# Output projection and second norm of a decoder layer on eight cores: w_o product tile by tile in its second half, squares summed by token, three of eight multiplies on GpSimd

## The chip, the cores and the metric

The kernel runs on the eight cores of one Trainium2 chip. Each core takes 256 of the 2048 prompt tokens and one of the eight sample sequences (4 tokens), so a core has 260 token columns, and runs the same program. The metric is the device time of the slowest core in microseconds. Nothing is exchanged between cores in the part described here.

## The reference, cut to what matters

One layer: a mixer (gated DeltaNet and sliding-window attention) whose outputs are concatenated, and then, for each token,

```
mix = concat([o_a, o_b]) @ w_o                       # 1024 x 1024
x   = x + gate_m * rmsnorm(mix, g_post_mix)          # the first norm
h   = rmsnorm(x, g_pre_ffn) * (1 + scale_f) + shift_f   # the second norm
y   = square(relu(h @ w_up)) @ w_down                # 1024 -> 4096 -> 1024
x   = x + gate_f * rmsnorm(y, g_post_ffn)            # the third norm
rmsnorm(x, w) = x * rsqrt(mean(x * x) + 1e-6) * w
```

Everything is float32. A large product is made in three passes of a faster format: each operand is split into a high part and a low part (hi x hi, hi x lo, lo x hi), so that every 128 x 128 block of weights costs three matmuls.

## The kernel before, in words

Data lie turned: the 1024 features are eight tiles (index d, or kk where they are the contracted side) of 128 partitions, and the 260 tokens are the columns. PSUM has eight banks, and product tile d is gathered in bank d, columns 0 to 259. Each engine has its own written-out program in `out_and_mlp`; the order on an engine is the order of that program, and engines meet at semaphores.

The w_o product (L2419 and after, by `three_pass`, L93) runs kk outside and d inside: 8 x 8 x 3 = 192 matmuls, and all eight banks are finished in the last round of kk, 0.36 us apart at full clock. ScalarE (L2508, L2510) and VectorE (L2607, L2609) make the splits that it needs. After kk 3 a semaphore (`s_oq`) tells SyncE to load the gate weights (L2367) into space of the stage before.

For the first norm ScalarE squares each bank (`square`, L2505), and VectorE evicts it times the gate column in two pieces, 256 prompt and 4 sample columns (`gated`, L2570 and L2571). TensorE sums the squares over the features with a matmul of ones for each tile (`sum_squares`, L2388), eight sums gathered in four strips of 32 partitions of bank 0. VectorE copies the row of sums to SBUF (L2575), TensorE turns it into one value by token, on the partitions (`turn_meansq`, L2394, six passes), VectorE scales it and adds eps (L2577, L2578), GpSimd takes the power -1/2 (L2553), TensorE spreads it over all partitions again (`spread_rrms`, L2416), and VectorE copies it out (L2580). Then VectorE multiplies tile d by it (L2598, in `normed`) and adds it to x_mid (L2618), alternating over the eight tiles: 16 operations.

For the second norm ScalarE squares each x_mid tile (L2505) and makes a scaled copy of it (L2521). The same chain follows: eight sums, row copy, turn, mean, power, spread, copy. The prompt tiles are then multiplied (L2626), shifted and split (L2529 on ScalarE, L2637 on VectorE), and the up projection starts with tile 0. The sample columns go the same way in single instructions (L2621 to L2632). While the first norm's multiplies run, TensorE makes three of four `gate_group` products (L2403, 16 passes each); the fourth runs after the second spread. ScalarE copies the groups' rows out (L2501).

The up projection (32 pieces) and the down projection (32 pieces) are products of the same three-pass form, 24 matmuls a piece, with weights loaded by SyncE and split by ScalarE (L2497) and VectorE (L2565). During the down projection finished banks are squared and evicted beside it, and their sums are put into TensorE's stream in pairs. The third norm ends with `normed` again: multiply (L2598) and add (L2657), and TensorE turns each tile back (L2485) for the output.

Of the kernel before, what the change touches and what calls it, by code (L numbers as in the profile page):

```python
# [70 lines left out]
class Mem:  # L71
# [11 lines left out]
    def sem(self, name):  # L83
        self.sems.append(self.nc.alloc_semaphore(name=name))
        return self.sems[-1]
# [2201 lines left out]
def out_and_mlp(nc, io, k):  # L2287


    with ExitStack() as ctx:  # L2290
# [38 lines left out]
        s_t, s_x1 = sem("normed_step"), sem("x_mid_done")  # L2329
# [19 lines left out]
        with nc.Block() as block:  # L2349
# [31 lines left out]
            def _(pe):  # L2381
# [7 lines left out]

                def turn_meansq(which):  # L2390

                    pe.wait_ge(s_row0, which + 1)
                    for i, (at, n) in enumerate(TILES):
                        last = mm(ps[0:n, 0, OW + i:OW + i + 1], mean[:, at:at + n], k["pick"][:, 0:1], start=True, stop=True)  # L2394
                    last.then_inc(s_col, 1)
# [23 lines left out]
                for kk in range(KD):  # L2419
                    pe.wait_ge(s_ol, kk + 1)  # L2420
                    pe.wait_ge(s_wol, kk + 1)
                    for d in range(KD):
                        at = slice(d * P, (d + 1) * P)
                        last = three_pass(nc, ps[:, d, 0:OW], wohi[:, kk, at], wolo[:, kk, at], ahi[:, kk], alo[:, kk], kk == 0, kk == KD - 1)
                        if kk == KD - 1:
                            last.then_inc(s_o, 1)
                    if kk == KD // 2 - 1:
                        last.then_inc(s_oq, 1)
                for which in range(2):
                    if which == 0:  # L2430
                        pe.wait_ge(s_cp, 1)
                    else:
                        pe.wait_ge(s_rr, 1)
                    for d in range(KD):
                        last = sum_squares(which, d)
                    last.then_inc(s_sum, 1)
                    turn_meansq(which)
                    spread_rrms(which)
                    if which == 0:
                        pe.wait_ge(s_cp, KD)  # L2440
                        for g in range(LG - 1):
                            gate_group(g)
                    else:
                        gate_group(LG - 1)
# [45 lines left out]
            def _(act):  # L2490
# [36 lines left out]
                for d in range(KD):  # L2527
                    act.wait_ge(s_t, KD + d + 1)
                    a.activation(ahi[:, d, 0:OWN], mix[:, d, 0:OWN], ACT.Identity, bias=k["mshift"][:, 1, d, 0:1]).then_inc(s_ah, 1)  # L2529
# [19 lines left out]
            @block.gpsimd  # L2549
            def _(pool):  # L2550
                for which in range(3):
                    pool.wait_ge(s_ms, which + 1)
                    nc.gpsimd.tensor_tensor(rt[:], ms[:], k["nhalf"][:, 0:NO + 1], ALU.pow).then_inc(s_rt, 1)  # L2553
                pool.wait_ge(k["states_stored"], 64)

            @block.vector
            def _(dve):
# [15 lines left out]
                def meansq(which):  # L2573
                    dve.wait_ge(s_sum, which + 1)
                    v.tensor_copy(mean[:], ps[:, 0, 0:OW]).then_inc(s_row0, 1)  # L2575
# [18 lines left out]
                def normed(count, then):  # L2594

                    for d in range(KD + 1):
                        if d < KD:
                            v.tensor_tensor(mix[:, d], mix[:, d], rr[:], ALU.mult).then_inc(s_t, 1)  # L2598
                        if d > 0:
                            dve.wait_ge(s_t, count + d)  # L2600
                            then(d - 1)
# [55 lines left out]
                normed(2 * KD, lambda d: v.tensor_tensor(mix[:, d], mix[:, d], x1[:, d], ALU.add).then_inc(s_y, 1))  # L2657
# [112 lines left out]
```

## Time and profile before

| | |
|---|---|
| median of 3 runs | 862.1 us (858.39 to 908.93) |
| the profiled execution's own time | 856.78 us |
| its span (slowest core, core 0) | 855.0 us; the eight cores 838.5 to 855.0 |
| mean granted TensorE clock, core 0 | 0.914 |
| busy, core 0 | PE 769.0, PEld 700.5, DVE 475.9, ACT 410.8, POOL 202.4 us |

The profile shows one execution on the slowest core. PE is TensorE's matmuls, PEld its weight loads, DVE VectorE, ACT ScalarE, POOL GpSimd; a granted clock of 1.0 is 2.4 GHz and of 0.5 is 1.2 GHz. A plain float32 matmul shows as two passes. The tile `w_o_raw` is also the space of the norms' working tiles (`mix`, `sq`), so these appear under that name.

### The profile page before, as it was taken

How to read it: one execution, taken by the hardware profiler on the slowest of the kernel's cores; microseconds unless marked ns; L12 is line 12 of the kernel's file. 1: busy time of each engine (PE TensorE's matmuls, PEld its weight loads, DVE VectorE, ACT ScalarE, POOL GpSimd, SP SyncE). 2: the span in 40 equal slices, each digit the busy share in tenths (PEclk: the TensorE clock that was granted, in tenths of full speed). 3: DMA queues.
4: the chain of work that ended last, by engine and by line, in shares of the span. 5: the costliest groups of instructions: out<-in, count | busy, mean ns of one | idle time of the engine just before them, and what ended most of it. 6: DMA issues, size and time to landing. Idle time of an engine off the chain costs nothing. (4 is left out here: it accounts for less than half of the span.)

```text
span 855.0 us, 20245 instructions; the slowest of 8 cores (838.5 to 855.0 us)
## 1 busy us (share of the span) xinstructions
PE 769.0 (90%) x8146; PEld 700.5 (82%) x8146; DVE 475.9 (56%) x1173; ACT 410.8 (48%) x973; POOL 202.4 (24%) x404
## 2 busy tenths in 40 slices
PE   3837999999999999999999986996979999999996
PEld 1436988989898989989899984755949999999994
DVE  2145654656475666756686315645467666654443
ACT  2166563745637374656455233536345555533331
POOL 3003566565454455535004000000000000000000
PEclk9558899999999999999899987998878888899997
DMA  8765626152423404012354017576623554555521
GB/s 263 235 156 141 162 53 168 42 133 53 105 68 80 117 15 81 12 25 68 83 138 92 5 33 227 158 220 183 203 83 103 178 165 151 186 176 179 183 65 50
DMA packets 146927, 103.38 MB, mean 121 GB/s; under 512 B 48941, under 2 KB 135258, under 8 KB 146834
## 3 DMA queue, kind: packets, MB, share of 16 engines
q1 hardware_dynamic: 146834, 102.09, 43.3%
q8 instruction: 65, 1.06, 0.5%
q14 instruction: 28, 0.23, 0.1%
HBM read 94.54 MB, written 7.39 MB: 119 GB/s over the span
## 5 line engine op out<-in xcount | busy, mean ns | idle before, releaser
L95 PE MATMUL proj_ps<-h_hi,w_in_hi 128*128 128x260 f32 (+1 forms) x640 | 193.2, 302 | 12.3 <-DVE h_lo L1260 11.7
L96 PE MATMUL proj_ps<-h_lo,w_in_hi 128*128 128x260 f32 (+1 forms) x640 | 185.3, 290 | 0.0
L97 PE MATMUL proj_ps<-h_hi,w_in_lo 128*128 128x260 f32 (+1 forms) x640 | 184.8, 289 | 0.0
L1087 DVE SCALAR_TENSOR_TENSOR chunk_convolved<-proj_ps,taps,chunk_convolved 128x256 f32<-128x256 f32 x204 | 98.6, 483 | 115.8 <-ACT chunk_convolved L891 96.1
L95 PEld LDWEIGHTS proj_ps<-h_hi,w_in_hi 128*128 128x128 f32 x640 | 125.0, 195 | 17.7 <-issue 14.6
L96 PEld LDWEIGHTS proj_ps<-h_lo,w_in_hi 128*128 128x128 f32 x640 | 124.9, 195 | 0.0
L97 PEld LDWEIGHTS proj_ps<-h_hi,w_in_lo 128*128 128x128 f32 x640 | 124.8, 195 | 0.0
L2565 DVE TENSOR_TENSOR w_lo<-w_raw,w_hi 128x1024 fp32r<-128x1024 f32 x64 | 78.3, 1225 | 54.6 <-ACT w_hi L2497 54.5
L2497 ACT CAST w_hi<-w_raw 128x1024 fp32r<-128x1024 f32 x64 | 66.4, 1040 | 43.0 <-PE out_ps L97 43.0
L891 ACT ACTIVATE chunk_convolved<-proj_ps,taps 128x256 f32<-128x256 f32 x68 | 32.2, 474 | 107.5 <-PE proj_ps L97 107.1
L95 PE MATMUL out_ps<-mixed_then_h_hi,w_hi 128*128 128x260 f32 x256 | 78.1, 305 | 0.9 <-DVE mixed_then_h_lo L2637 0.9
L96 PE MATMUL out_ps<-mixed_then_h_lo,w_hi 128*128 128x260 f32 x256 | 77.4, 303 | 0.0
L97 PE MATMUL out_ps<-mixed_then_h_hi,w_lo 128*128 128x260 f32 x256 | 77.4, 302 | 0.0
L95 PE MATMUL out_ps<-u_hi,w_hi 128*128 128x260 f32 x256 | 72.7, 284 | 0.0
L97 PE MATMUL out_ps<-u_hi,w_lo 128*128 128x260 f32 x256 | 72.3, 283 | 0.0
L96 PE MATMUL out_ps<-u_lo,w_hi 128*128 128x260 f32 x256 | 72.2, 282 | 0.0
L2553 POOL TENSOR_TENSOR rrms_by_token<-meansq_by_token,nhalf 128x3 f32<-128x3 f32 x3 | 2.6, 850 | 253.7 <-DVE meansq_by_token L2578 253.7
L95 PEld LDWEIGHTS out_ps<-mixed_then_h_hi,w_hi 128*128 128x128 f32 x256 | 55.1, 215 | 1.8 <-issue 1.8
L96 PEld LDWEIGHTS out_ps<-mixed_then_h_lo,w_hi 128*128 128x128 f32 x256 | 55.3, 216 | 0.0
L97 PEld LDWEIGHTS out_ps<-mixed_then_h_hi,w_lo 128*128 128x128 f32 x256 | 55.2, 216 | 0.0
L95 PEld LDWEIGHTS out_ps<-u_hi,w_hi 128*128 128x128 f32 x256 | 48.2, 188 | 1.3 <-issue 1.3
L97 PEld LDWEIGHTS out_ps<-u_hi,w_lo 128*128 128x128 f32 x256 | 48.2, 188 | 0.0
(508 smaller groups left out, 1690.8 us busy)
## 6 DMA issues: line engine op xcount, KB each, us to landing
w_raw<-in_w_up SPq DMA_DIRECT2D x16, 1024.0 KB, 5.5
w_raw<-in_w_down SPq DMA_DIRECT2D x16, 1024.0 KB, 5.2
w_in_raw<-in_w_in SPq DMA_DIRECT2D x22, 512.0 KB, 4.5
p_w_ada_cols<-in_w_ada SPq DMA_DIRECT2D x4, 2048.0 KB, 16.7
w_ada_cols<-in_w_ada SPq DMA_DIRECT2D x8, 1024.0 KB, 5.8
oT<-in_x_prompt SPq DMA_DIRECT2D x14, 512.0 KB, 5.3
x_turned<-in_x_turned SPq DMA_DIRECT2D x28, 256.0 KB, 4.5
w_in_raw<-in_w_ada SPq DMA_DIRECT2D x8, 512.0 KB, 5.3
```

The costliest lines, as they stand in the source:

```text
L95: nc.tensor.matmul(out, whi, mhi, start=first, stop=False)
L96: nc.tensor.matmul(out, whi, mlo, start=False, stop=False)
L97: return nc.tensor.matmul(out, wlo, mhi, start=False, stop=last)
L891: ins = a.activation(yb[:, q], src[:, 1:1 + OWN], ACT.Copy, scale=k["taps"][:, c:c + 1])
L1087: v.scalar_tensor_tensor(yb[:, q], pp[:, q, t + 1:t + 1 + OWN], k["taps"][:, t * CC + c:t * CC + c + 1], yb[:, q], ALU.mult, ALU.add).then ...
L2497: a.copy(whi[:, n % RING], raw_piece(n)).then_inc(s_wh, 1)
L2553: nc.gpsimd.tensor_tensor(rt[:], ms[:], k["nhalf"][:, 0:NO + 1], ALU.pow).then_inc(s_rt, 1)
L2565: v.tensor_tensor(wlo[:, n % RING], raw_piece(n), whi[:, n % RING].bitcast(F32), ALU.subtract).then_inc(s_wl, 1)
```

## The change

In the second half of the w_o product (kk 4 to 7) the loops are exchanged: tile d is finished over kk 4 to 7 before the next begins. From tile 2 on, the square sum of tile d-2 is issued behind tile d's matmuls, and the last two behind them all. The second norm's squares are summed by a new helper, `sum_by_token`: the squares are the stationary operand and a single column of ones is moved, for three groups of tokens, gathered over the eight tiles straight into one value by token; the row copy and the turn of that norm are gone. The first gate group runs after the first spread, the second and third behind the token sums of tiles 1 and 5, the fourth after the second spread. In the first and third norm GpSimd multiplies tiles 1, 4 and 7 by the spread values, and VectorE the other five.

```diff
--- before.py
+++ after.py
@@ -2326,7 +2326,8 @@
         s_row0, s_col = sem("meansq_row_done"), sem("meansq_turned")
         s_gm, s_gr, s_gt, s_gc = sem("gate_summed"), sem("gate_rows_read"), sem("gate_turned"), sem("gate_step")
         s_ms, s_rt, s_rs, s_rr = sem("meansq_done"), sem("rrms_done"), sem("rrms_spread"), sem("rrms_read")
-        s_t, s_x1 = sem("normed_step"), sem("x_mid_done")
+        s_t, s_tp, s_x1 = sem("normed_step"), sem("normed_by_pool"), sem("x_mid_done")
+        POOLED = len(range(1, KD, 3))
         s_h, s_hs, s_ah, s_al = sem("h2_done"), sem("h2_row_step"), sem("h2_hi_split"), sem("h2_lo_split")
         s_wr = [sem(f"w_loaded_{q}") for q in range(RING)]
         s_wh, s_wl, s_pm = sem("w_hi_split"), sem("w_lo_split"), sem("piece_done")
@@ -2387,9 +2388,17 @@
                     at = B32 * (d % 4)
                     return mm(ps[at:at + B32, 0, 0:OW], k["ones"][:, 0:B32], sq[:, d, :], start=(d < 4), stop=(d >= 4), skip_group_check=True)
 
+                def sum_by_token(which, d):
+
+                    pe.wait_ge(s_sq, which * KD + d + 1)
+                    for i, (at, n) in enumerate(TILES):
+                        last = mm(ps[0:n, 0, OW + i:OW + i + 1], sq[:, d, at:at + n], k["ones"][:, 0:1], start=(d == 0 and i == 0), stop=(d == KD - 1),
+                                  skip_group_check=True)
+                    return last
+
                 def turn_meansq(which):
 
-                    pe.wait_ge(s_row0, which + 1)
+                    pe.wait_ge(s_row0, (which + 1) // 2 + 1)
                     for i, (at, n) in enumerate(TILES):
                         last = mm(ps[0:n, 0, OW + i:OW + i + 1], mean[:, at:at + n], k["pick"][:, 0:1], start=True, stop=True)
                     last.then_inc(s_col, 1)
@@ -2416,32 +2425,40 @@
                         last = mm(ps[:, 0, at:at + n], rt[0:n, i:i + 1].broadcast_to([n, P]), k["ident"][0:n, 0:n], start=True, stop=True)
                     last.then_inc(s_rs, 1)
 
-                for kk in range(KD):
+                def product(d, kk):
+                    at = slice(d * P, (d + 1) * P)
+                    return three_pass(nc, ps[:, d, 0:OW], wohi[:, kk, at], wolo[:, kk, at], ahi[:, kk], alo[:, kk], kk == 0, kk == KD - 1)
+
+                for kk in range(KD // 2):
                     pe.wait_ge(s_ol, kk + 1)
                     pe.wait_ge(s_wol, kk + 1)
                     for d in range(KD):
-                        at = slice(d * P, (d + 1) * P)
-                        last = three_pass(nc, ps[:, d, 0:OW], wohi[:, kk, at], wolo[:, kk, at], ahi[:, kk], alo[:, kk], kk == 0, kk == KD - 1)
-                        if kk == KD - 1:
-                            last.then_inc(s_o, 1)
-                    if kk == KD // 2 - 1:
-                        last.then_inc(s_oq, 1)
-                for which in range(2):
-                    if which == 0:
+                        last = product(d, kk)
+                last.then_inc(s_oq, 1)
+                for d in range(KD):
+                    for kk in range(KD // 2, KD):
+                        if d == 0:
+                            pe.wait_ge(s_ol, kk + 1)
+                            pe.wait_ge(s_wol, kk + 1)
+                        last = product(d, kk)
+                    last.then_inc(s_o, 1)
+                    if d >= 2:
                         pe.wait_ge(s_cp, 1)
-                    else:
-                        pe.wait_ge(s_rr, 1)
-                    for d in range(KD):
-                        last = sum_squares(which, d)
-                    last.then_inc(s_sum, 1)
-                    turn_meansq(which)
-                    spread_rrms(which)
-                    if which == 0:
-                        pe.wait_ge(s_cp, KD)
-                        for g in range(LG - 1):
-                            gate_group(g)
-                    else:
-                        gate_group(LG - 1)
+                        sum_squares(0, d - 2)
+                sum_squares(0, KD - 2)
+                sum_squares(0, KD - 1).then_inc(s_sum, 1)
+                turn_meansq(0)
+                spread_rrms(0)
+                pe.wait_ge(s_cp, KD)
+                gate_group(0)
+                pe.wait_ge(s_rr, 1)
+                for d in range(KD):
+                    last = sum_by_token(1, d)
+                    if d % 4 == 1:
+                        gate_group(1 + d // 4)
+                last.then_inc(s_col, 1)
+                spread_rrms(1)
+                gate_group(LG - 1)
 
                 def piece(n, bank, moving_hi, moving_lo, first, stop, ready=None):
                     pe.wait_ge(s_wl, n + 1)
@@ -2525,7 +2542,7 @@
                 act.wait_ge(s_hs, 3)
                 a.copy(ahi[:, :, OWN:], mix[:, :, OWN:]).then_inc(s_ah, 1)
                 for d in range(KD):
-                    act.wait_ge(s_t, KD + d + 1)
+                    act.wait_ge(s_t, KD - POOLED + d + 1)
                     a.activation(ahi[:, d, 0:OWN], mix[:, d, 0:OWN], ACT.Identity, bias=k["mshift"][:, 1, d, 0:1]).then_inc(s_ah, 1)
                 act.wait_ge(s_gm, LG)
                 gate_rows(LG - 1)
@@ -2551,6 +2568,11 @@
                 for which in range(3):
                     pool.wait_ge(s_ms, which + 1)
                     nc.gpsimd.tensor_tensor(rt[:], ms[:], k["nhalf"][:, 0:NO + 1], ALU.pow).then_inc(s_rt, 1)
+                    if which != 1:
+                        pool.wait_ge(s_rr, which + 1)
+                        pool.wait_ge(s_cp, KD if which == 0 else 2 * KD)
+                        for d in range(1, KD, 3):
+                            nc.gpsimd.tensor_tensor(mix[:, d], mix[:, d], rr[:], ALU.mult).then_inc(s_tp, 1)
                 pool.wait_ge(k["states_stored"], 64)
 
             @block.vector
@@ -2571,8 +2593,9 @@
                     v.tensor_scalar(mix[:, d, OWN:], ps[:, d, OWN:OW], k["gate_col"][:, f, d, 1:2], None, ALU.mult).then_inc(s_cp, 1)
 
                 def meansq(which):
-                    dve.wait_ge(s_sum, which + 1)
-                    v.tensor_copy(mean[:], ps[:, 0, 0:OW]).then_inc(s_row0, 1)
+                    if which != 1:
+                        dve.wait_ge(s_sum, (which + 1) // 2 + 1)
+                        v.tensor_copy(mean[:], ps[:, 0, 0:OW]).then_inc(s_row0, 1)
                     dve.wait_ge(s_col, which + 1)
                     v.tensor_scalar(ms[:, 0:NO], ps[:, 0, OW:OW + NO], 1.0 / D, EPS, ALU.mult, ALU.add)
                     v.tensor_scalar(ms[0:NS, NO:], ps[0:NS, 0, OW + NO:OW + NO + 1], 1.0 / D, EPS, ALU.mult, ALU.add).then_inc(s_ms, 1)
@@ -2591,13 +2614,16 @@
                                         op).then_inc(s_gc, 1)
                     dve.wait_ge(s_gc, 3)
 
-                def normed(count, then):
+                def normed(which, then):
 
                     for d in range(KD + 1):
-                        if d < KD:
+                        if d < KD and d % 3 != 1:
                             v.tensor_tensor(mix[:, d], mix[:, d], rr[:], ALU.mult).then_inc(s_t, 1)
                         if d > 0:
-                            dve.wait_ge(s_t, count + d)
+                            if (d - 1) % 3 == 1:
+                                dve.wait_ge(s_tp, which * POOLED + (d - 1) // 3 + 1)
+                            else:
+                                dve.wait_ge(s_t, which * (KD + KD - POOLED) + d - (d + 1) // 3)
                             then(d - 1)
 
                 v.memset(ms[:], 1.0).then_inc(s_m0, 1)
@@ -2654,7 +2680,7 @@
                             gated(1, d, s_sq, 2 * KD + d + 1)
                 meansq(2)
                 dve.wait_ge(s_cp, 2 * KD)
-                normed(2 * KD, lambda d: v.tensor_tensor(mix[:, d], mix[:, d], x1[:, d], ALU.add).then_inc(s_y, 1))
+                normed(1, lambda d: v.tensor_tensor(mix[:, d], mix[:, d], x1[:, d], ALU.add).then_inc(s_y, 1))
                 for half, i in BY_DVE:
                     dve.wait_ge(s_yT, half + 1)
                     v.tensor_copy(*row_parts(half, i)).then_inc(s_rowv, 1)
```

## Rows read from the trace of the kernel before

**Rows 1.** Busy time by stretch; columns: PE, PEld, DVE, ACT, POOL, granted clock, DMA.
```profile
625.40:628.00 2.60, 2.60 (x29) 1.22 (x32) 2.46 (x7) 0.83 (x3) 0.00 (x0) 0.50 0.08 24
...
630.00:632.00 2.00, 1.92 (x21) 0.76 (x14) 1.68 (x6) 2.00 (x7) 0.00 (x0) 0.95 0.00 0
...
636.00:639.00 3.00, 2.30 (x22) 1.03 (x21) 2.19 (x9) 1.10 (x4) 0.00 (x0) 0.67 0.00 0
639.00:642.00 3.00, 2.78 (x12) 2.79 (x12) 3.00 (x10) 2.21 (x5) 0.00 (x0) 0.50 0.00 0
644.00:700.00 56.00, 56.00 (x434) 56.00 (x433) 37.02 (x55) 29.99 (x53) 0.00 (x0) 0.85 0.51 151
```

**Rows 2.** Chain of waits from product to norms; columns: start, us, engine, tile, line.
```profile
617.12 0.48 DVE w_o_raw L2570
...
621.38 0.34 DVE square_sum_rows L2575
621.77 0.74 PE out_ps L2394 x6
...
623.73 1.75 PE out_ps L2416 x6
...
625.96 0.77 DVE w_o_raw L2598 x2
...
634.52 0.16 DVE meansq_by_token L2577
...
844.36 0.77 DVE w_o_raw L2598 x2
...
849.20 0.35 DVE w_o_raw L2657
```

**Rows 3.** Timeline of TensorE, 618 to 636 us; columns: start, us, operation, idle.
```profile
618.75 0.28 PE L97 MATMUL out_ps<-mixed_then_h_hi,w_o_parts 128*128 128x260 f32 x1
618.97 1.17 PE L2388 MATMUL out_ps<-w_o_raw,ones 128*32 128x260 f32 x16
...
625.39 5.15 PE L2403 MATMUL out_ps<-w_gate,scT 128*32 128x256 f32 x48
...
635.72 1.02 PE L2416 MATMUL out_ps<-ident,rrms_by_token 128*128 128x128 f32 x6 [1.24 <-POOL rrms_by_token L2553]
```

**Rows 4.** Timeline at the end of the down projection.
```profile
838.26 0.28 PE L97 MATMUL out_ps<-u_hi,w_lo 128*128 128x260 f32 x1
...
839.00 0.48 DVE L2570 TENSOR_SCALAR w_o_raw<-out_ps,gate_col 128x256 f32<-128x256 f32 x1 [2.27 <-ACT w_o_raw L2505]
...
839.68 0.43 DVE L2575 COPY square_sum_rows<-out_ps 128x260 f32<-128x260 f32 x1
```

**Rows 5.** Timeline of TensorE around a pair of sums inside the down projection.
```profile
778.45 0.28 PE L97 MATMUL out_ps<-u_hi,w_lo 128*128 128x260 f32 x1
778.66 0.63 PE L2388 MATMUL out_ps<-w_o_raw,ones 128*32 128x260 f32 x4
779.23 0.40 PE L95 MATMUL out_ps<-u_hi,w_hi 128*128 128x260 f32 x1
```

**Rows 6.** Timeline of ScalarE in the first norm.
```profile
627.17 0.42 ACT L2505 ACTIVATE w_o_raw<-x_mid 128x260 f32<-128x260 f32 x1 [7.71 <-DVE x_mid L2618]
...
627.90 0.40 ACT L2505 ACTIVATE w_o_raw<-x_mid 128x260 f32<-128x260 f32 x1
```

**Rows 7.** GpSimd's groups by form: busy us, mean ns of one, idle before.
```profile
L1289 POOL TENSOR_TENSOR x_turned<-x_turned,x_rrms_rows 128x512 f32<-128x512 f32 x28 | 35.3, 1293 | 21.8 <-ACT x_rrms_rows L935 20.1 <-DMA x_turned<-in_x_turned 1.7
...
L1327 POOL TENSOR_TENSOR blocks_XT<-blocks_XT,block_products 64x64 f32<-64x64 f32 x8 | 2.5, 311 | 0.6
```

**Rows 8.** Line 1102 on VectorE, duration min/median/max in ns.
```profile
L1102 DVE SCALAR_TENSOR_TENSOR kv<-chunk_tanh,chunk_convolved x72: 414/415/1403, 73.3 to 474.5; 128x256 f32<-128x256 f32 x72
```

**Rows 9.** Timeline of VectorE, 145 to 149 us.
```profile
145.81 1.40 DVE L1102 SCALAR_TENSOR_TENSOR kv<-chunk_tanh,chunk_convolved 128x256 f32<-128x256 f32 x1
```

**Rows 10.** Timeline of GpSimd, 144 to 149 us.
```profile
145.65 2.70 POOL L1289 TENSOR_TENSOR x_turned<-x_turned,x_rrms_rows 128x512 f32<-128x512 f32 x2 [1.71 <-DMA x_turned<-in_x_turned]
```

## The prediction

> **What bounds the kernel now.** I read the busy time by stretch first. In the up projection, 644 to 700 us, TensorE is busy for 56.00 of 56.00 us [rows 1]: there the time is TensorE's, and the change touches nothing in it. What the change can move is the stretch in front, from the end of the w_o product to the first matmul of the up projection, and the last norm behind the down projection. So I read the chain of waits there [rows 2]. It hops between engines: VectorE's evictions (617.12 to 621.38), the copy of the sums' row, the six turning products on TensorE (0.74), the power on GpSimd, the spreading products (1.75), the first multiply (625.96), then the x_mid steps, and the same once more (token sums read at 634.52). No engine is full; every step is a latency on the path, so each microsecond added or taken there shows in the total. After this stretch nothing absorbs it, since TensorE has no idle time to give back.
>
> The sum is made against the profiled execution: 856.8 us, of which 855.0 are its span. The median of the three runs shown is 862.1, 5.3 above it, and I add that at the end.
>
> **Step 1, product by tile.** The last product starts at 618.75 and the copy of the sums' row, which needs the last eviction, starts at 621.38 by the chain, 621.3 when I walk back from its queue [rows 2, 3]: 2.6 us. The eight square sums are issued in 1.17 us from 618.97 [rows 3] and are over long before: VectorE's evictions bind, not the sums. In the new order tile d is complete every 1.5 us, so seven of eight evictions lie beside the product. What is left is the form that the down projection already has at its end: last product 838.26, last eviction 839.00, copy 839.68 [rows 4], 1.42 us. Gain 2.6 - 1.4 = 1.2.
> The price: after tiles 2 to 6 a square sum now sits between two products of the stream (the sum behind tile 7 sits after the last product, where it costs nothing, as it runs while ScalarE squares). The only such place in the trace is a pair of sums in the down projection: product 778.45, sums 778.66, next product 779.23 [rows 5]. Without them the next product would start 0.12 later; with them 0.78, so 0.66 is lost, and the first weight load after it costs 0.1 more (that matmul takes 0.40 where its neighbour takes 0.28): 0.76. The two sums of the pair start together, in different column groups, so one sum alone takes as long. Five of these are 3.8 us. Step 1 together: 3.8 - 1.2 = **+2.6**.
> Below, the price is bounded by the passes alone, without the gaps around them: their 0.63 [rows 5] less the 0.14 by which the last one runs beside the next product, 0.49, so 2.5 - 1.2 = +1.3; above, 0.85 each if the clock is granted at 0.85 as in the up projection [rows 1], +3.1. I take the measured place.
> The Trainium skill (TensorE: Matmul & The Clock Gate, Step-by-step: what each phase is for) says that the queue pulls a weight load ahead of running matmuls. By that rule only the streaming would be paid and the step would be +1.3. The gaps of 0.21 before and 0.31 after the pair speak against it here.
> The waits that the product now has in tile 0 (for the splits of kk 4 to 7) cost nothing: ScalarE and VectorE are idle for many microseconds ahead of the evictions, so those splits are long done. The gate weights' DMAs and the SP queue keep their signal after kk 3.
>
> **Step 2, second norm's squares by token.** It removes the row copy and the turn: from the last sum to 634.52 the old path has the copy at 0.44, the turn at 0.74 and their gaps, about 1.4 us. It adds, for each tile, three matmuls with the squares as weights and one moving column: the form of the turn, six passes, 0.74 alone at full clock [rows 2], about 0.65 back to back. Eight of them are 5.2 us of TensorE where the eight old sums were two passes each. And two of the four gate groups now stand between them, behind tiles 1 and 5. Three groups took 5.15 us at the 1.2 GHz level [rows 1, 3]: 1.72 each, 0.86 at 2.4 GHz. Before, they ran while TensorE had nothing to do; now tiles 2 and 6 queue behind them.
> What sets the end is the clock. It stood at 0.50 from 625.4 on and came back at 630 behind the unbroken three gate groups [rows 1]; it fell again (0.67, then 0.50) behind the turn and the spread. The new order has no unbroken run like that: one group, then narrow products, one group, narrow products. I take 1.2 GHz for all of it. The spread takes 1.75 at that level and 1.02 at the other [rows 2, 3], a ratio of 1.7, so a token sum is 0.65 x 1.7 = 1.15 (bounds 1.0 and 1.3).
> From the first multiply on (old: 625.96): first square ready at 1.3; then 8 x 1.15 + 2 x 1.72 = 12.6, plus 0.2 to read: 14.1. Old: 634.52 - 625.96 = 8.6. **+5.5** (bounds +4.3 and +6.7). The squares themselves come every 0.73 us from ScalarE [rows 6], faster than TensorE takes them. The second spread then runs at 1.2 GHz too: 1.75 for 1.02, **+0.7** (or 0).
>
> **Step 3, GpSimd multiplies three of eight.** VectorE has 13 operations left of 16, at 0.34 each. A GpSimd product of 128x260 is in no row: 128x512 takes 1.29, 64x64 0.31 [rows 7], so 0.31 + (260-64) x 0.98/448 = 0.74. But the two engines do not run beside one another in such operations. Line 1102 on VectorE, which reads two SBUF tensors, takes 415 ns and once 1403 [rows 8]: at 145.81, where GpSimd had begun a product at 145.65 [rows 9, 10]. It waited 0.99 us, until that product's 1.29 were nearly over. So GpSimd holds VectorE for about 0.14 less than its own duration, here 0.6. Three of them are 1.8, against 3 x 0.34 = 1.0 saved, and VectorE waits at tile 1 besides. In the first norm this is hidden: TensorE is later anyway. In the last norm it is on the path: multiplies and adds from 844.36 to 849.55 [rows 2], 5.2; new 13 x 0.34 + 1.8 = 6.2: **+1.0**. Without the exclusion -1.0; these are the bounds.
> The Trainium skill (SBUF — State Buffer, Who interferes with whom) states that a VectorE instruction with two SBUF inputs and a GpSimd instruction that reads SBUF exclude each other for a whole instruction. By it this term is +1.0, and the trace's 1403 ns agrees.
>
> **Sum.** 2.6 + 5.5 + 0.7 + 1.0 = +9.8 us: 866.6 for the profiled execution, 871.9 as a median.
>
> **Rivals.**
> Rival A, the clock stays or comes back to 2.4 GHz in the token sums. For it: one gate group and the spread are dense enough to lift it on some cores. Against: they are short. Then eight sums and two groups are 8 x 0.65 + 2 x 0.86 = 6.9, and x_mid's last tile, late by GpSimd's hold, ends 7.2 after the first multiply; with the group behind tile 5 the read comes at about 9.1, +0.5. Sum 2.6 + 0.5 + 0 + 1.0 = +4.1: 866.2.
> Rival B, not slower: GpSimd truly runs beside VectorE, in the two norms. Its place is the x_mid chain and the last chain. The last gives -1.0; at full clock the read after the token sums comes at 8.4 instead of 8.6, -0.2; the sums in the product at streaming cost +1.3. Together 0.1: 862.2. It decides if VectorE's operations keep 0.42 us beside a GpSimd product and that product stays under 0.8. Against it stands the 1403 ns.
> Rival C, slower by more than 2%, 17 us: a TensorE that has been at 1.2 GHz for the whole stretch also starts the up projection so and stays there longer. Now it holds 0.50 from 639 to 642 [rows 1], at the front of the up projection. Every microsecond more of that loses half of one; 12 more lose 6, and with every bound at its high end (3.1 + 6.7 + 0.7 + 1.2 = 11.7) the sum is +17.7: 879.8. It decides from 11 us on. Against it: the dense products of the up projection have brought the clock back every time.
>
> **How the numbers follow.** Forecast 0.53 (871.9; its own range 866.5 to 876.5), rival A 0.25 (866.2), rival B 0.13 (862.2), rival C 0.04 (879.8), 0.05 for a median disturbed by what is not the kernel. The range 860 to 877 holds the first three with their bounds. 2% is 17 us, about what a measurement of this kernel tells from no change; forecast, A and B all lie inside it: faster 0.01, within 0.94, slower 0.05.
>
> **What would show it.** Step 1: the product's tiles in the new trace 1.4 us apart for tiles 0 to 2 and 0.7 to 0.8 more with each sum; last product to copy 1.4 us. If the sums cost under 0.25 each, step 1 is a gain and I am wrong there. Step 2: granted clock 0.50 between the gate groups; token sums 1.1 us apart; 14 us from first multiply to the token read (9 in rival A). Step 3: GpSimd's six products at 0.7 to 1.1 us, a VectorE operation beside each lengthened to about 1; the last norm 6.2 us long. VectorE at 0.42 throughout would refute it.

## The result, and the profile after

The changed kernel takes 872.65 us in the median of four runs (869.15 to 899.67), against 861.82 for the kernel before. The ratio is 1.0111 with a 95% interval of 1.0073 to 1.0148: slower by 9.5 us (6 to 13), within the 2% band. The forecast was 871.9 and a loss of 9.8 us, the range 860 to 877. The ratio rests on comparable runs; two runs of these sets stood over 25 us higher, in the kernel before as in the changed one, and are left out of it.

The profiled execution took 869.56 us. Span and granted clock of its fastest and its slowest core:

```profile
core 0: 855.6 us, clock 0.932
...
core 4: 867.8 us, clock 0.913
```

I read the places in the order of the chain. VectorE's timeline first: the evictions of the w_o product (L2592), with the idle time before each.

```profile
615.98 0.48 DVE L2592 TENSOR_SCALAR w_o_raw<-out_ps,gate_col 128x256 f32<-128x256 f32 x1 [0.85 <-ACT w_o_raw L2522]
...
617.58 0.48 DVE L2592 TENSOR_SCALAR w_o_raw<-out_ps,gate_col 128x256 f32<-128x256 f32 x1 [0.98 <-ACT w_o_raw L2522]
...
620.06 0.48 DVE L2592 TENSOR_SCALAR w_o_raw<-out_ps,gate_col 128x256 f32<-128x256 f32 x1 [1.87 <-ACT w_o_raw L2522]
...
629.15 0.48 DVE L2592 TENSOR_SCALAR w_o_raw<-out_ps,gate_col 128x256 f32<-128x256 f32 x1 [1.57 <-ACT w_o_raw L2522]
...
629.84 0.43 DVE L2598 COPY square_sum_rows<-out_ps 128x260 f32<-128x260 f32 x1
```

Two early tiles come 1.60 us apart (615.98, 617.58). The eviction at 620.06 stands 2.48 us behind: from there on a square sum lies in every interval. The last is at 629.15, and the row copy follows at 629.84. The granted clock was 0.81 here (columns: stretch, busy PE, PEld, DVE, ACT, POOL, granted clock and DMA):

```profile
614.00:619.00 5.00, 5.00 (x35) 4.35 (x34) 1.84 (x6) 1.16 (x3) 0.00 (x0) 0.81 0.85 213
```

So at this clock a sum adds 2.48 - 1.60 = 0.88 us. Here is TensorE around one sum, at the full clock again, and at the end of the product:

```profile
626.23 0.28 PE L97 MATMUL out_ps<-mixed_then_h_hi,w_o_parts 128*128 128x260 f32 x1
626.44 0.62 PE L2389 MATMUL out_ps<-w_o_raw,ones 128*32 128x260 f32 x2
627.00 0.39 PE L95 MATMUL out_ps<-mixed_then_h_hi,w_o_parts 128*128 128x260 f32 x1
...
628.42 0.28 PE L97 MATMUL out_ps<-mixed_then_h_hi,w_o_parts 128*128 128x260 f32 x1
628.63 1.17 PE L2389 MATMUL out_ps<-w_o_raw,ones 128*32 128x260 f32 x6
```

From the product at 626.23 to the next product at 627.00 there are 0.77 us instead of 0.12, one lone sum of two passes in between. At the end, the last product starts at 628.42 and the copy at 629.84: 1.42 us, the figure of [rows 4]. Before, it was 2.6 [rows 2, 3].

The chain of waits, from the first multiply of the first norm to the token read of the second:

```profile
633.80 0.44 DVE w_o_raw L2621
...
634.27 0.84 DVE x_mid L2644
635.11 0.88 DVE w_o_raw L2621
635.99 0.90 DVE x_mid L2644
...
637.38 1.11 PE out_ps L2395 x5
...
640.27 4.24 PE out_ps L2395 x23
644.51 1.78 PE out_ps L2412 x14
...
648.46 0.16 DVE meansq_by_token L2600
```

VectorE's second, third and fourth operations take 0.84, 0.88 and 0.90 (0.34 each along the chain before), and then TensorE has the path alone: token sums and gate groups without a gap from 637.38 to 648.43. From 633.80 to 648.46 are 14.7 us; before, 8.6 [rows 2]. The columns of the next view are stretch, busy PE, PEld, DVE, ACT, POOL, granted clock and DMA:

```profile
628.40:634.00 5.60, 3.85 (x37) 2.21 (x35) 1.88 (x7) 0.39 (x1) 1.00 (x2) 1.00 0.58 182
634.00:640.00 6.00, 4.04 (x36) 2.56 (x28) 5.93 (x14) 3.92 (x11) 2.58 (x3) 0.51 0.00 0
640.00:646.00 6.00, 6.00 (x44) 4.60 (x40) 0.15 (x1) 1.98 (x6) 0.00 (x0) 0.50 0.00 0
...
658.00:660.00 2.00, 2.00 (x19) 2.00 (x18) 1.41 (x3) 1.60 (x4) 0.00 (x0) 0.99 0.00 0
```

The granted clock goes to 0.50, the 1.2 GHz level, at 634 and stays there, while TensorE is busy for all 6.00 us of 640 to 646. It comes back only at 658, inside the up projection.

The third norm, all engines; GpSimd's line holds its three products:

```profile
855.59 2.73 POOL L2575 TENSOR_TENSOR w_o_raw<-w_o_raw,rrms 128x260 f32<-128x260 f32 x3 [1.62 <-DVE rrms L2603]
856.01 0.84 DVE L2683 TENSOR_TENSOR w_o_raw<-w_o_raw,x_mid 128x260 f32<-128x260 f32 x1
856.77 0.95 DVE L2621 TENSOR_TENSOR w_o_raw<-w_o_raw,rrms 128x260 f32<-128x260 f32 x1
...
857.65 0.95 DVE L2683 TENSOR_TENSOR w_o_raw<-w_o_raw,x_mid 128x260 f32<-128x260 f32 x1
858.53 0.41 DVE L2621 TENSOR_TENSOR w_o_raw<-w_o_raw,rrms 128x260 f32<-128x260 f32 x1
```

Three VectorE operations are at 0.84, 0.95 and 0.95 us while GpSimd works (855.59 to 858.32), and the next is at 0.41 again.

### The profile page after: what moved, and what is told of

It is laid out like the page before. It is cut to its first block and busy times, and to the rows that moved or that the text cites. A ratio compares the mean times of both kernels' runs of the same rounds, so it can differ in the third digit from the quotient of the medians.

```text
span 867.8 us, 20303 instructions; the slowest of 8 cores (855.6 to 867.8 us)
## 1 busy us (share of the span) xinstructions
PE 779.0 (90%) x8172; PEld 707.5 (82%) x8172; DVE 478.1 (55%) x1166; ACT 411.3 (47%) x973; POOL 207.6 (24%) x410
## 5 line engine op out<-in xcount | busy, mean ns | idle before, releaser
L95 PE MATMUL out_ps<-mixed_then_h_hi,w_hi 128*128 128x260 f32 x256 | 76.2, 298 | 0.6 <-DVE mixed_then_h_lo L2663 0.6
L97 PE MATMUL out_ps<-mixed_then_h_hi,w_lo 128*128 128x260 f32 x256 | 75.6, 295 | 0.0
L95 PEld LDWEIGHTS out_ps<-mixed_then_h_hi,w_hi 128*128 128x128 f32 x256 | 52.5, 205 | 1.5 <-issue 1.5
L97 PEld LDWEIGHTS out_ps<-mixed_then_h_hi,w_lo 128*128 128x128 f32 x256 | 52.7, 206 | 0.0
L96 PEld LDWEIGHTS out_ps<-mixed_then_h_lo,w_hi 128*128 128x128 f32 x256 | 52.7, 206 | 0.0
```

Source lines behind the costliest of these rows:

```text
L95: nc.tensor.matmul(out, whi, mhi, start=first, stop=False)
L96: nc.tensor.matmul(out, whi, mlo, start=False, stop=False)
L97: return nc.tensor.matmul(out, wlo, mhi, start=False, stop=last)
```

## The experiments

All started from the kernel before, except the changed kernel repeated, and each ratio is against runs of the kernel before on the same chip. The table gives the length of stages in us, as medians over the eight cores of one profiled execution each, from the start of the named instruction to the start of the next: first to last matmul of the w_o product; last product to first token read; token read to first copy of rrms; that copy to the second norm's token read; token read to the second copy of rrms; down projection; third copy of rrms to the end of the last add.

| kernel | product | to read | to rrms | to 2nd read | to 2nd rrms | down | last norm |
|---|---|---|---|---|---|---|---|
| before | 25.66 | 3.78 | 2.51 | 9.02 | 2.43 | 94.19 | 5.99 |
| changed | 29.69 | 2.67 | 2.25 | 15.12 | 2.97 | 95.03 | 6.58 |
| tile order, sums between | 28.29 | 2.67 | 2.25 | 9.02 | 2.25 | 94.19 | 5.99 |
| tile order, sums last | 24.54 | 2.67 | 2.25 | 9.02 | 2.25 | 94.18 | 5.99 |
| token sums, gates between | 25.92 | 3.69 | 2.97 | 14.35 | 2.97 | 94.63 | 5.99 |
| token sums, gates first | 24.47 | 3.78 | 2.25 | 11.30 | 2.97 | 94.19 | 5.99 |
| gates first, two wide products a sum | 24.54 | 3.78 | 2.25 | 14.25 | 4.30 | 94.18 | 5.98 |
| gates first, six wide products a sum | 24.55 | 3.78 | 2.25 | 14.69 | 2.87 | 94.19 | 5.99 |
| GpSimd multiplies | 24.61 | 3.78 | 2.25 | 10.21 | 2.97 | 94.19 | 6.58 |
| GpSimd only writes | 24.72 | 3.81 | 2.25 | 9.02 | 2.46 | 94.13 | 5.99 |
| GpSimd reads a scratch tile | 24.49 | 3.81 | 2.25 | 10.19 | 2.97 | 94.13 | 7.26 |
| all sums last | 24.64 | 2.67 | 2.25 | 9.02 | 2.25 | 91.88 | 5.98 |
| changed, once more | 28.85 | 2.67 | 2.61 | 15.11 | 2.97 | 94.19 | 6.58 |

The product's length also hangs on the granted clock (24.56 to 26.96 over the cores of the kernel before, where it was 0.81 for some), so step 1 is read from experiments that ran at the full clock.

**Tile order with the sums between the tiles** (the change's product loop alone):

```diff
-                for kk in range(KD):
+                for kk in range(KD // 2):
...
+                for d in range(KD):
+                    for kk in range(KD // 2, KD):
...
+                    if d >= 2:
+                        pe.wait_ge(s_cp, 1)
+                        sum_squares(0, d - 2)
+                sum_squares(0, KD - 2)
+                sum_squares(0, KD - 1).then_inc(s_sum, 1)
```

> Before, with the first part of the change alone: tile by tile over kk 4 to 7, a square sum behind each tile from tile 2 on. Theory (each lone sum costs TensorE 0.75 us between two products at full clock, 0.97 at the granted clock of 0.81; the last eviction no longer waits behind seven others): product about 4 us longer, last product to token read 2.7 us instead of 3.8, total +2.6 to +3.5 us over before. Rival (the product grew for another reason, such as gathering in one bank): the same here, but then e2 keeps it. Rival (the whole loss of the change is the clock in the second norm): here 0 or below.

**Tile order with all sums behind the product:**

```diff
-                    if d >= 2:
-                        pe.wait_ge(s_cp, 1)
-                        sum_squares(0, d - 2)
-                sum_squares(0, KD - 2)
-                sum_squares(0, KD - 1).then_inc(s_sum, 1)
+                pe.wait_ge(s_cp, 1)
+                for d in range(KD):
+                    last = sum_squares(0, d)
+                last.then_inc(s_sum, 1)
```

> As e1, but all eight square sums are issued behind the last product. Theory: the product takes its old time (about 25 us), seven sums run while ScalarE squares the last tile, last product to token read 2.7 us: total -1.1 us against before. Rival (tile order itself is slow): the product stays 4 us longer. Rival (eight sums behind the product queue up): product's old time, but last product to token read 3.3 us or more.

The ratios to the kernel before are 1.0018 (0.9983 to 1.0052) and 0.9972 (0.9912 to 1.0031); neither is clear of 1 by itself. The traces are: 28.29 against 24.54, so the five sums between tiles cost 3.75 us, 0.75 each, and tile order as such costs nothing (24.54, where the shortest product of the kernel before is 24.56). The last product to the token read is 2.67 in both, 1.11 less than before. The first expectation put a sum at 0.97 us for the granted clock of 0.81; the evictions above give 0.88. Timeline of TensorE with the sums between (a lone sum in each row):

```profile
619.09 0.63 PE L2388 MATMUL out_ps<-w_o_raw,ones 128*32 128x260 f32 x2
...
621.27 0.62 PE L2388 MATMUL out_ps<-w_o_raw,ones 128*32 128x260 f32 x2
```

Every 2.18 us one tile, 1.43 of them product. And with the sums last, all engines (product, the eight sums, VectorE's row copy):

```profile
631.15 0.28 PE L97 MATMUL out_ps<-mixed_then_h_hi,w_o_parts 128*128 128x260 f32 x1
631.36 1.17 PE L2388 MATMUL out_ps<-w_o_raw,ones 128*32 128x260 f32 x16
...
632.57 0.43 DVE L2582 COPY square_sum_rows<-out_ps 128x260 f32<-128x260 f32 x1
```

The eight sums start 0.21 us after the last product, are issued in 1.17, and the copy still comes at 1.42. The sums in the stream bought nothing.

**Token sums alone, with the gate groups between them as in the change:**

```diff
+                gate_group(0)
+                pe.wait_ge(s_rr, 1)
+                for d in range(KD):
+                    last = sum_by_token(1, d)
+                    if d % 4 == 1:
+                        gate_group(1 + d // 4)
+                last.then_inc(s_col, 1)
+                spread_rrms(1)
+                gate_group(LG - 1)
```

> Before, with the token sums alone, gate groups between them as in the change. Theory: first copy of rrms to the second norm's token read 15 us instead of 9.0 and granted clock 0.5 there for 20 us or more; the second spread 1.74 us instead of 1.0 to 1.7; total +6 to +6.7 us. Rival (the clock is low because GpSimd's hold strings x_mid out and TensorE waits for squares): without GpSimd's multiplies the clock comes back and the stretch is 9 to 10 us, +0.5 to +1.

14.35 us on all eight cores instead of 9.02, with the clock at 0.50 for 24 to 27 us: ratio 1.0101 (1.0032 to 1.0169). GpSimd's part of the change isn't in this kernel, so it does not cause the low clock. The rival falls. Against the changed kernel's 15.12, 0.77 us are left to GpSimd.

**The same with the three gate groups ahead of the token sums:**

```diff
+                for g in range(LG - 1):
+                    gate_group(g)
+                pe.wait_ge(s_rr, 1)
+                for d in range(KD):
+                    last = sum_by_token(1, d)
```

> As e3, but the three gate groups stand ahead of the token sums, in one piece as before. Theory (the clock comes back behind an unbroken run of gate groups, and one token sum takes 1.08 us at 1.2 GHz and 0.65 at 2.4 GHz): clock back to 1.0 about 5 us after the spread, token sums 0.56 to 0.65 us each, stretch about 10 us, total +1 us against before. Rival (narrow products take 1.1 us whatever the clock, or the clock drops again among them at once): stretch 13 us or more, total +4 us.

Half right. TensorE's three gate groups, the eight token sums and the second spread:

```profile
628.74 4.44 PE L2411 MATMUL out_ps<-w_gate,scT 128*32 128x256 f32 x48
633.11 6.99 PE L2394 MATMUL out_ps<-ones,w_o_raw 128*128 128x1 f32 x48
641.33 1.74 PE L2424 MATMUL out_ps<-ident,rrms_by_token 128*128 128x128 f32 x6 [1.23 <-POOL rrms_by_token L2560]
```

The clock did come back behind the gate groups, and then went down again in the middle of the token sums, on all eight cores. The columns of the next view are stretch, busy PE, granted clock and DMA:

```profile
632.00:635.50 3.50, 3.50 (x42) 0.98 0.02 6
635.50:641.00 5.50, 4.60 (x28) 0.50 0.00 0
```

By the starts of the sums, the first four take 0.66 us each and the last four 1.07, the rows of one token sum being 0.112 us apart at 2.4 GHz and 0.215 at 1.2 GHz. So the price of the level is seen inside one kernel. The stage is 11.30 us, not 10, and the ratio 1.0062 (1.0016 to 1.0108).

The fall at 635.5 came behind 3.50 us in which TensorE was busy for 3.50, with the end of the gate groups and then with token sums. The Trainium skill (TensorE: Matmul & The Clock Gate, Why this matters for your kernels) advises against idle gaps between matmul bursts; here there was no gap, and the clock went down. What is issued matters too.

**Wide products between the token sums**, their result unused:

```diff
+                    for i in range(2 if d < KD - 1 else 16):
+                        mm(ps[:, 7, 0:OW], whi[:, 0, i % KD], ahi[:, i % KD], start=True, stop=True)
```

> As e4, with wide products (260 columns, their result unused) put into TensorE's stream: two behind each of the first seven token sums and sixteen behind the last, where TensorE waits for GpSimd's power. Theory (the clock goes down because the token sums are narrow, and 1.08 us a sum is the price of the low level): granted clock stays 1.0 from the gate groups to the up projection, a token sum keeps its 0.66 us, the second spread takes 1.02 us instead of 1.74, and in spite of 14 products more (0.24 us for each sum) the stretch is no longer than e4's 11.3 us. Rival (the clock falls for another reason, such as the gaps before): it falls to 0.5 again among the sums, the stretch is 13 us or more.

The clock went down again on all eight cores; a sum and its two products take 0.89 us ahead of the fall and 1.50 behind it, and the stage is 14.25 us (ratio 1.0084, 1.0051 to 1.0117). The sixteen products behind the last sum then hold the second spread up: 4.30 us to the second copy of rrms. The point of the fall isn't the same everywhere: on core 2 the same stream kept 1.0 until the seventh sum, and its stage is 11.9 us. As far as this run goes, its rival may be right that the clock falls whatever is issued:

```profile
634.00:637.00 3.00, 3.00 (x31) 0.99 0.00 0
637.00:640.00 3.00, 3.00 (x17) 0.50 0.00 0
```

So the same with six behind each sum instead of two:

> As e10, with six wide products behind each of the first seven token sums instead of two (0.72 us at the full clock for each sum). Theory (a stream of mostly narrow matmuls lets the clock fall though TensorE has no gap, and wide ones hold it): granted clock stays 1.0 from the gate groups on, a token sum takes 0.66 us and the whole of a sum and its six products 1.4 us, second spread 1.02 us, stretch 12 to 13 us although it issues 28 products more than e10, which took 14.3. Rival (the clock falls at this place whatever is issued): it falls to 0.5 again, a sum and its six products take 2.4 us, the stretch is 18 us or more.

```profile
636.00:640.00 4.00, 4.00 (x40) 1.00 0.00 0
...
644.00:648.00 4.00, 4.00 (x36) 1.00 0.00 0
```

```profile
636.28 0.73 PE L2394 MATMUL out_ps<-ones,w_o_raw 128*128 128x1 f32 x6
...
648.59 0.92 PE L2424 MATMUL out_ps<-ident,rrms_by_token 128*128 128x128 f32 x6
```

Now the clock holds 1.0 through all eight token sums on every core, a sum takes 0.55 to 0.66 by the starts, sum and six products 1.37, and the second spread 0.92 instead of 1.74. So the place alone does not decide it; what TensorE is given there does. This is one execution of each of the two kernels. The stage is 14.69 us, longer than the 12 to 13 that I had expected: the first sum starts only 4.3 us after the copy of rrms, behind the gate groups, and the last one 9.7 us after the first; I had not counted the 4.3 in full. It is a measurement of the clock, not a gain.

**GpSimd's multiplies alone** (the change's `normed` and the three products on GpSimd):

```diff
+                        for d in range(1, KD, 3):
+                            nc.gpsimd.tensor_tensor(mix[:, d], mix[:, d], rr[:], ALU.mult).then_inc(s_tp, 1)
...
-                        if d < KD:
+                        if d < KD and d % 3 != 1:
```

> Before, with GpSimd's three multiplies alone, in the first and the third norm. Theory (a GpSimd product that reads SBUF and a VectorE operation with two SBUF inputs shut each other out): three VectorE operations lengthened to 0.84 to 0.96 us in each norm, last norm 6.6 us instead of 6.0 from the copy of rrms to the last add and 0.5 us more from there to the end; first norm +0.3 as ScalarE paces it; total +1.2 to +1.6 us. Rival (GpSimd helps and the losses seen in the change come from elsewhere): no VectorE operation over 0.5 us, total -1 to -2 us.

The ratio is 1.0033 (1.0002 to 1.0064). The last norm has 6.58 us instead of 5.99, as expected. The first norm misses: 10.21 instead of 9.02, +1.2 and not +0.3. On five of the eight cores the second spread stands at the low clock in addition, though no token sum is in this kernel.

**GpSimd writes only, and GpSimd reads a tile of its own**, all sixteen operations staying with VectorE:

```diff
+                        for i in range(6):
+                            nc.gpsimd.memset(idle_w[:, i], 0.0)
```

> Before, with six memsets by GpSimd of a scratch tile of its own beside the multiplies of the first and third norm; nothing else changed, all sixteen operations stay VectorE's. Theory (the shared part is what reads SBUF): VectorE's operations stay at 0.42 us, norms as before. Rival (any GpSimd work beside VectorE holds it up): VectorE operations of 0.6 us and more beside the memsets, last norm longer by 0.5 us or more.

```diff
+                        for i in range(3):
+                            nc.gpsimd.tensor_tensor(idle_w[:, i], idle_w[:, i + 3], idle_w[:, i + 3], ALU.mult)
```

> As e6, but three GpSimd products of a scratch tile that nobody waits for, instead of memsets. Theory (reads shut each other out whatever the tile): three VectorE operations of 0.84 to 0.96 us in each norm although VectorE waits for nothing of GpSimd's; last norm longer by about 1.5 us than before (all sixteen operations plus three holds of 0.5). Rival (in the change VectorE waited for GpSimd's result by semaphore, or the same tile's rows): VectorE at 0.42 us throughout, last norm as before.

Beside the memsets (GpSimd's row, then VectorE's sixteen multiplies with min/median/max in ns) nothing is lengthened:

```profile
838.21 1.59 POOL L2558 MEMSET pool_scratch<- 128x260 f32 x6 [1.82 <-DVE rrms L2585]
```

```profile
L2603 DVE TENSOR_TENSOR w_o_raw<-w_o_raw,rrms x16: 421/422/429, 629.0 to 842.6; 128x260 f32<-128x260 f32 x16
```

Beside products that nobody waits for (GpSimd's row, then VectorE's):

```profile
844.38 2.38 POOL L2559 TENSOR_TENSOR pool_scratch<-pool_scratch 128x260 f32<-128x260 f32 x3 [1.62 <-DVE rrms L2586]
```

```profile
844.34 1.19 DVE L2604 TENSOR_TENSOR w_o_raw<-w_o_raw,rrms 128x260 f32<-128x260 f32 x2
845.45 0.84 DVE L2663 TENSOR_TENSOR w_o_raw<-w_o_raw,x_mid 128x260 f32<-128x260 f32 x1
846.21 0.84 DVE L2604 TENSOR_TENSOR w_o_raw<-w_o_raw,rrms 128x260 f32<-128x260 f32 x1
846.98 0.41 DVE L2663 TENSOR_TENSOR w_o_raw<-w_o_raw,x_mid 128x260 f32<-128x260 f32 x1
```

Three VectorE operations are longer (one of them inside the first row's pair), and the last norm has 7.26 us instead of 5.99: three holds of 0.42. No semaphore and no common tile is involved; with the memsets beside it, it is the reading of SBUF. While both work, one VectorE operation starts every 0.76 us (845.45, 846.21): its own 0.34 and the hold of 0.42. GpSimd's products are 0.76 to 0.83 us apart in the same time, so the engines take turns, one operation of each. The Trainium skill (SBUF — State Buffer, Who interferes with whom) says that a VectorE instruction with two SBUF inputs contends with a GpSimd instruction that reads SBUF and not with one that only writes it. Both halves are what these two runs show, one execution each.

**All sums last, also in the third norm**, a version meant to beat both:

```diff
-                    if q == 1 and d % 2 == 1 and d > 1:
-                        pe.wait_ge(s_cp, KD + 1)
-                        for e in (d - 3, d - 2):
-                            sum_squares(2, e)
-                sum_squares(2, KD - 2)
+                pe.wait_ge(s_cp, KD + 1)
+                for e in range(KD - 1):
+                    sum_squares(2, e)
```

> Before, with the product tile by tile and all eight square sums behind it (as e2), and in the third norm, too, all sums behind the down projection instead of three pairs between its pieces. Theory: as e2 -1.1 us, and the three pairs at 0.76 us each go out of the down projection, -2.3 us, while the last sums still end with ScalarE's last square: total -3.4 us against before, ratio 0.996. Rival (seven sums behind the last product delay the last one): the last product to the token read grows by 0.5 us or more in the third norm, total -2.5 us.

The median is 849.68 us against 854.71 on the same chip, ratio 0.9944 (0.9916 to 0.9973): faster than the kernel before by 4.8 us (2 to 7). The stages give 3.4 of it: the down projection has 91.88 us instead of 94.19, the first norm's tail 2.67 instead of 3.78. The end of the down projection (last product, the eight sums, the copy):

```profile
827.41 0.28 PE L97 MATMUL out_ps<-u_hi,w_lo 128*128 128x260 f32 x1
827.62 1.17 PE L2388 MATMUL out_ps<-w_o_raw,ones 128*32 128x260 f32 x16
...
828.83 0.43 DVE L2580 COPY square_sum_rows<-out_ps 128x260 f32<-128x260 f32 x1
```

1.42 us from the last product to the copy, as with two sums there. The rival falls.

**The changed kernel once more**, on one of the chips of the experiments:

> The changed kernel once more, on the chip of the experiments. Theory (the parts add up): stages as measured one by one: product +3.8, its tail -1.1, first rrms copy to second norm's token read 15.1 (5.3 from the token sums and gate groups between, 0.8 from GpSimd's multiplies on top), second spread +0.5, last norm +0.6; total +9 to +11 us. The up projection is expected at the time it has in the kernel before on this chip (96 us a core at the full clock), which makes the longer up projection of some cores in the changed kernel's first profile (100 to 104 us) a matter of the execution. Rival (the change drives the granted clock of the up projection down): 100 us and more there in most cores of a die also here, total +12 us and more.

The ratio there is 1.0176, with a wide interval (1.0074 to 1.0279): in two of its four runs a pair of cores had a mean clock of 0.90 to 0.91. The other two took 862.36 and 863.44 us. The kernel before has seven runs on this chip without such a pair, and their median is 852.67, 10 us less. The stages repeat those of the first profile. The up projection takes 95.9 to 96.3 us on six cores, as in most of the other experiments (95.7 to 96.6), and 107.8 on cores 0 and 1 (of which core 0 stands here beside core 2):

```profile
core 0: 873.5 us, clock 0.897
...
core 2: 859.2 us, clock 0.932
```

A long up projection also stands in the profile of the token sums alone (108 us on four cores), and in no profile of the other experiments. The kernel before has it too: 104 to 105.5 us on cores 0 to 3 of its profile, 96 to 97 on the others. And on this chip pairs of cores near 0.91 stand in its runs as well (863.0 and 859.3 us at 0.905 and 0.912 in one). So the change does not bring it about alone. Whether it makes it more frequent is open; these few executions can't tell.

## Why the prediction was right, and which of its terms were not

The parts measured one by one: 2.6 (sums between tiles 3.75, tail -1.1), 5.3 (token sums and the gate groups between them), 0.8 (GpSimd in the first norm), 0.5 (second spread at the low clock), 0.6 (GpSimd in the last norm): 9.8 us. The forecast was 9.8 and the ratio says 9.5 (6 to 13). The agreement of the sum is better than that of its terms, and in part luck.

- **Step 1 holds** in its three numbers: 0.76 forecast for a lone sum and 0.75 measured, 1.42 from the last product to the copy, +2.6 together. The lower bound (streaming alone, 0.49) and with it the rule on weight loads pulled ahead did not come about. (The 0.14 in that bound isn't in the row: 778.66 + 0.63 ends 0.06 behind 779.23.) At the granted clock of 0.81 the kernel pays 0.88 for a sum.
- **Step 2 holds**: the clock stayed low as forecast, 14.7 us against 14.1 forecast; a token sum has 1.07 us and not 1.15. Alone, the token sums and the gate groups give +5.3 where +5.5 was forecast; the rest of the gap to 14.7 is GpSimd's. The second spread has its +0.7 only against a core where it ran at 2.4 GHz before (2.97 for 2.25); by the medians it is +0.5. Rival A (clock back, +4.1) is seen on one core of eight in the first profile, core 5, with one short return of the clock and 14.12 us instead of 15.12. Its price of +0.5 for this stage was reached nowhere: that core has +5.1, and with all the gate groups first, where the clock holds for four sums, it is +2.3.
- **Step 3's mechanism was right and two of its terms were mis-sized.** "In the first norm this is hidden: TensorE is later anyway" failed: +0.8 in the changed kernel, +1.2 alone. GpSimd's hold comes at the beginning of the chain (the adds of tiles 0 and 1 and the multiply between them). The second square starts 3.1 us after the first multiply (636.90) instead of 1.9, and TensorE's later sums queue behind it; a delay of the first links is paid however late the last is. Alone it costs more, because there ScalarE's squares, 0.71 apart, all follow the second one, while TensorE at 1.2 GHz would not have begun its second sum before 2.8 anyway (624.70 less 621.89 in the kernel with the token sums alone). In the last norm I had +1.0, and up to the last add it is +0.6. The new length was right, 6.1 (855.55 to 861.66) for 6.2: the holds are 0.42, 0.54 and 0.54, not 0.6, and 0.12 of waiting between the multiply and the add of tile 0 comes on top. The old length was read too short: 5.2 ends where the chain leaves VectorE, one add too early. The sixteen operations take 5.5, from 844.36 to 849.88:

```profile
849.12 0.76 DVE L2657 TENSOR_TENSOR w_o_raw<-w_o_raw,x_mid 128x260 f32<-128x260 f32 x2
```

Behind the last add TensorE has tiles left to turn, and there more is lost: from the third copy of rrms to the last copy of turned rows (medians over the cores) the changed kernel and the multiplies alone take 8.9 to 9.2 us, the kernels without GpSimd's products 7.7 to 8.3. By the middle of each group that is 0.9 and not 0.6, so that +1.0 came out nearly right by two errors, and the parts add up to 10.1.

- Rival B (GpSimd beside VectorE) is refuted by the scratch tile run. Rival C did not come: the clock came back 4.2 us into the up projection (before: 4.7).

The terms are off by +0.8 (GpSimd in the first norm), -0.4 (in the last, up to its last add), -0.2 (token sums) and -0.2 (second spread), and these offset one another. The two profiled executions also differ outside these steps: by their medians over the cores, the w_o product starts 2.4 us later (594.6 for 592.3), where nothing was changed, and the up and the down projection are 1.3 and 0.8 us longer, at a lower granted clock. No term of mine holds these: the profiled execution took 869.56 us where the sum gave 866.6. The ratio over several runs does not need them.

## What to carry to other kernels

A reduction that hangs on TensorE's stream only by its last element belongs behind the stream, where TensorE waits for ScalarE anyway, not between the large products: there each small fp32 sum of 260 columns cost 0.75 us, behind it nothing. Before moving multiplies to GpSimd look whether VectorE's work beside it reads two SBUF tensors; if so, each GpSimd product takes some of VectorE's time (here 0.42 to 0.54 us each), and it costs most on the first links of a chain. And a stretch in which TensorE changes from wide matmuls to ones with a single moving column should be priced at 1.2 GHz until a trace shows otherwise.

## What the runs showed of the hardware that was not expected

- The granted clock fell to 0.50 behind 3.50 us in which TensorE had no gap (the end of the gate groups, then token sums of one moving column), on all eight cores. With six wide products behind each sum it held, with two it did not.
- A token sum, six passes with 128, 128 and 4 columns of weights and one moving column, takes 0.66 us at 2.4 GHz and 1.07 at 1.2 GHz.
- Taking three pairs of 32-column sums out of the down projection gave back 2.3 us, 0.77 a pair; one lone sum costs as much as a pair.
- A GpSimd product of 128x260 held VectorE for only 0.42 us, though its own time in the trace is some 0.8 (2.38 us for three): while both worked, one operation of each went through every 0.76 us. In the changed kernel the second and third hold were 0.54; why they are longer isn't shown.
